# Routing ahead of a mixture of experts: the router on the transposed residual, one-hot and gather ahead of the pair weights

**Trace summary.** How to read it: one execution, slowest core, us unless ns; L and a number is a source line. 1 busy time by engine, 2 the same in 40 slices (tenths; PEclk the granted TensorE clock), 3 DMA queues, 4 the chain that set the end, 5 groups by cost and what they waited for, 6 DMA issues and landing times.

```text
span 1735.0 us, 28396 instructions
## 1 busy us (share of the span) xinstructions
PE 1704.2 (98%) x9640; PEld 1482.5 (85%) x9640; DVE 1353.2 (78%) x1448; ACT 1170.2 (67%) x1361; POOL 54.9 (3%) x75
## 2 busy tenths in 40 slices
PE   8999999999999999989999999999999999999997
PEld 8988999999989888968888888888888888888886
DVE  6775575455457754779899999999998999999997
ACT  5565644444444665458887888787888878888876
POOL 3000000000000000010000000000000000000200
PEclk9999999999999999999999999999999999999999
DMA  9544466666656433799999999999999999999993
GB/s 338 181 113 116 132 235 190 185 185 191 183 164 197 122 110 112 246 370 393 378 375 385 373 385 375 368 397 375 364 396 371 382 379 376 383 379 367 371 382 123
DMA packets 169325, 496.53 MB, mean 286 GB/s; under 512 B 15152, under 2 KB 17216, under 8 KB 168752
## 3 DMA queue, kind: packets, MB, share of 16 engines
q1 hardware_dynamic: 165024, 480.57, 77.3%
q0 software_dynamic: 4240, 15.14, 2.7%
HBM read 482.54 MB, written 13.11 MB: 286 GB/s over the span
## 4 chain that ended last, share of the span: by engine, by line
PE 92%; ACT 3%; DVE 3%; issue 1%; DMA 0%; POOL 0%; ACTq 0%; POOLq 0%; DVEq 0%
PE ps L1815 86%; PE ps L2243 1%; ACT probs L1095 1%; PE ps L2053 1%; PE ps L2036 1%; PE ps L2023 1%; DVE wlo L1290 1%; PE ps L2025 0%; ACT probs L1087 0%; PE ps L2250 0%; ACT whi L962 0%; PE ps L1867 0%; DVE row_max L1496 0%; DVE probs L1518 0%; DVE probs L1491 0%
## 5 line engine op out<-in xcount | busy, mean ns | idle before, releaser
L1290 DVE TENSOR_TENSOR wlo<-raw,whi 128x1024 fp32r<-128x1024 f32 (+1 forms) x768 | 913.8, 1219 | 273.4 <-ACT whi L962 246.5
L962 ACT ACTIVATE whi<-raw 128x1024 fp32r<-128x1024 f32 (+1 forms) x768 | 801.9, 1058 | 310.0 <-PE ps L1815 297.2
L1815 PE MATMUL ps<-whi,xg_hi 128*128 128x512 f32 x896 | 352.5, 393 | 3.0 <-DVE xg_lo L1704 1.9
L1815 PE MATMUL ps<-wlo,xg_hi 128*128 128x512 f32 x896 | 349.6, 390 | 0.0
L1815 PE MATMUL ps<-whi,xg_lo 128*128 128x512 f32 x896 | 349.4, 390 | 0.0
L1815 PE MATMUL ps<-hT_hi,whi 128*128 128x256 f32 x896 | 258.9, 289 | 3.0 <-ACT gates L972 3.0
L1815 PE MATMUL ps<-hT_lo,whi 128*128 128x256 f32 x896 | 253.4, 283 | 0.0
L1815 PE MATMUL ps<-hT_hi,wlo 128*128 128x256 f32 x896 | 253.3, 283 | 0.0
L1815 PEld LDWEIGHTS ps<-whi,xg_hi 128*128 128x128 f32 x896 | 168.6, 188 | 37.5 <-DVE wlo L1290 3.6
L1815 PEld LDWEIGHTS ps<-wlo,xg_hi 128*128 128x128 f32 x896 | 168.6, 188 | 35.6
L1815 PEld LDWEIGHTS ps<-whi,xg_lo 128*128 128x128 f32 x896 | 168.7, 188 | 34.1
(11 more groups left out here) (334 smaller groups left out, 2042.0 us busy)
## 6 DMA issues: line engine op xcount, KB each, us to landing
raw<-in_w_down_exp SPq DMA_DIRECT2D x216, 512.0 KB, 5.7
raw<-in_w_gate_exp SPq DMA_DIRECT2D x210, 512.0 KB, 5.5
raw<-in_w_up_exp SPq DMA_DIRECT2D x120, 512.0 KB, 5.5
raw<-in_w_in SPq DMA_DIRECT2D x72, 512.0 KB, 3.7
vM<-in_w_up_exp SPq DMA_DIRECT2D x56, 512.0 KB, 5.7
kM<-in_w_up_exp SPq DMA_DIRECT2D x48, 512.0 KB, 6.3
raw<-in_w_gate_dense SPq DMA_DIRECT2D x28, 512.0 KB, 3.8
raw<-in_w_up_dense SPq DMA_DIRECT2D x28, 512.0 KB, 3.7
```

The costliest lines, as they stand in the source:

```text
L962: s.activation(whi[n % SPLIT][:, 0:w], raw[tile(key)][:, 0:w], ACT.Copy).then_inc(chunk_hi, 1)
L1290: v.tensor_tensor(wlo[n % SPLIT][:, 0:w], raw[tile(key)][:, 0:w], whi[n % SPLIT][:, 0:w].bitcast(F32), ALU.subtract).then_inc(chunk_split, 1)
L1815: ins = mm(o, lhsT, rhs, start=start and i == 0, stop=stop and i == 2, skip_group_check=True)
```

**Old kernel.**

| what | value |
|---|---|
| time, median of 3 runs | 1740.71 us (1738.26 to 1742.66) |
| the profiled execution: its own time / its span | 1736.78 us / 1735.0 us |
| TensorE (PE) busy | 1704.2 us, 98% |
| VectorE (DVE) busy | 1353.2 us, 78% |
| ScalarE (ACT) busy | 1170.2 us, 67% |
| GpSimd (POOL) busy | 54.9 us, 3% |
| chain that ended last, by engine | PE 92%, ACT 3%, DVE 3%, issue 1% |
| HBM read / written | 482.54 MB / 13.11 MB, 286 GB/s over the span |

**Reference program.**

```python
x = x + mixed @ w_out[l]
h = rms_norm(x, g_ffn[l])              # y = x * rsqrt(mean(x*x) + eps) * g
# layer 1:
logits = h @ w_router[0]               # 1024 x 8
top_v, top_i = lax.top_k(logits, 2)
top_w = softmax(top_v)
# each token goes to its two experts; each expert's tokens are gathered,
# y = (silu(h_e @ w_gate[e]) * (h_e @ w_up[e])) @ w_down[e]   (3584 wide), times top_w
# and added back to x; then the last rms_norm
```

**Patch.**

- GpSimd multiplies the second layer's norm vector `g_ffn` into the router's weights, early in layer 0 (eight small loads and one product); their split moves behind that.
- The router takes the transposed residual x itself, not the normed rows. Since a token's factor `rstd` doesn't change its order of logits, it is applied only to the difference of its top two.
- The transposes of x's first column half stand among the last output products, those of the second half behind them; the router's products come in two halves. On VectorE the split of the first half stands ahead of the last addition to x, that of the second half between the first tile's norm and the second tile's.
- The norm is still made for the gather. Its split is in two halves, behind the pair difference and behind the one-hot, and GpSimd waits for both.
- The one-hot is made from the ranks directly, ahead of the number of turns, the table of routes and the pair weights; operations on masks and routes are fewer and wider; the counts' product stands behind the ranks', in another bank.
- The first expert chunks are split ahead of the routing (two on ScalarE, one on VectorE, the second behind the gather), and ScalarE reads the number of turns behind the gathered rows.

```diff
--- before.py
+++ after.py
@@ -879,6 +882,13 @@
             for l in range(DEPTH):
                 rstd_of(2 * l + 1)
                 load_gain(2 * l + 2, A["g_ffn"][l])
+                if l == 0:
+
+                    for k in range(KD):
+                        pool.dma_start(wr_gain[:, k:k + 1], A["g_ffn"][1, P * k:P * (k + 1)].unsqueeze(1)).then_inc(router_loaded, 16)
+                    pool.wait_ge(router_loaded, 16 * (KD + 1))
+                    nc.gpsimd.tensor_tensor(wr[:, :, :], wr[:, :, :], wr_gain.unsqueeze(2).to_broadcast([P, KD, EXPERTS]),
+                                            ALU.mult).then_inc(wr_scaled, 1)
 
                 pool.wait_ge(chunk_used, tl.after("chunk", ("qa", l, 3)))
@@ -897,13 +907,15 @@
                     nc.gpsimd.memset(slot_w[:, :], 0.0).then_inc(routing_constants, 1)
 
                     nc.gpsimd.memset(route[:, :, :], -1.0).then_inc(routing_constants, 1)
-                    nc.gpsimd.iota(token[:, :], pattern=[[P, NT]], base=0, channel_multiplier=1,
-                                   allow_small_or_imprecise_dtypes=True).then_inc(routing_constants, 1)
+                    pool.wait_ge(routing_constants, 3)
+
+                    nc.gpsimd.iota(route[:, :, 3:3 + 2 * NT:2], pattern=[[0, 2 * EXPERTS + 1], [P, NT]], base=0,
+                                   channel_multiplier=1, allow_small_or_imprecise_dtypes=True).then_inc(routing_constants, 1)
...
+                    nc.gpsimd.iota(iotaS[:, :], pattern=[[1, SLOTS]], base=1, channel_multiplier=0,
@@ -915,7 +927,7 @@
             pool.dma_start(normed_rows.rearrange("(t p) d -> p t d", p=P), normed).then_inc(rows_stored, 16)
             pool.wait_ge(rows_stored, 16)
 
-            pool.wait_ge(normed_split, 1)
+            pool.wait_ge(normed_split, 2)
             pool.wait_ge(hT_split, tl.after("hT_split", ("hT", 3, 3)))
             nc.gpsimd.memset(y_rows, 0.0).then_inc(y_cleared, 1)
             pool.wait_ge(y_cleared, 1)
@@ -1141,14 +1158,19 @@
                 if l == 0:
                     for key in late_k[0:2]:
                         hi_of(key)
+                if l:
+                    for key in moe_loop[0:AHEAD]:
+                        hi_of(key, 0)
                 for half in range(2):
                     for t in range(NT):
                         eng.wait_ge(x_added, tl.after("x_added", ("out", l, half, t)))
                         square(x, half, t)
+                    if l:
+                        transposed_part(("hT", 2 * l + 1), half)
                 if l == 0:
                     for key in late_k[2:4] + dense_first[0:2]:
                         hi_of(key)
-                transposed(("hT", 2 * l + 1))
+                    transposed(("hT", 2 * l + 1))
@@ -1194,12 +1216,13 @@
                         hi_of(key)
 
 
-            s.activation(normed_hi[:, :, :], normed, ACT.Copy).then_inc(normed_hi_ready, 1)
             copy_out(("router",), logitsT[:, :], ps[2][0:EXPERTS, 0:TOK])
+            eng.wait_ge(norm_done, NT * 5)
+            for half in range(2):
+                cols = slice(512 * half, 512 * (half + 1))
+                s.activation(normed_hi[:, :, cols], normed[:, :, cols], ACT.Copy).then_inc(normed_hi_ready, 1)
             eng.wait_ge(diff_ready, 1)
             s.activation(pair_e[:, :], pair_d[:, :], ACT.Exp).then_inc(ratio_ready, 1)
-            eng.wait_ge(turns_ready, 1)
-            turns = s.value_load(turns_i[0:1, 0:1], min_val=EXPERTS, max_val=2 * EXPERTS)
...
-            turn_starts(0)
             gathered_hi()
+            eng.wait_ge(turns_ready, 1)
+            turns = s.value_load(turns_i[0:1, 0:1], min_val=EXPERTS, max_val=2 * EXPERTS)
             with s.Fori(0, turns) as e:
@@ -1560,22 +1589,32 @@
                     if n and l == 0:
                         for key in late_k[0:2]:
                             lo_of(key)
+                    if n and l:
+                        lo_of(moe_loop[0], 0)
                     for t in range(NT):
                         wait_full(eng, ("out", l, n, t))
                         cols = x[:, t, 512 * n:512 * n + 512]
                         v.tensor_tensor(cols, area(("out", l, n))[:, 512 * t:512 * (t + 1)], cols,
                                         ALU.add).then_inc(x_added, 1)
                         if n and t == 0:
+                            if l:
+                                for i in range(2):
+                                    transposed_piece(("hT", 2 * l + 1), i)
                             norm_mean(2 * l + 2, 0)
-                norm_apply(2 * l + 2, 0, x, normed)
-                norm_mean(2 * l + 2, 1)
                 if l == 0:
+                    norm_apply(2, 0, x, normed)
+                    norm_mean(2, 1)
                     lo_of(late_k[2])
-                norm_apply(2 * l + 2, 1, x, normed)
-                if l == 0:
+                    norm_apply(2, 1, x, normed)
                     for key in late_k[3:] + dense_first[0:2]:
                         lo_of(key)
-                transposed(("hT", 2 * l + 1))
+                    transposed(("hT", 1))
+                else:
+                    norm_apply(4, 0, x, normed)
+                    for i in range(2, 4):
+                        transposed_piece(("hT", 3), i)
+                    norm_mean(4, 1)
+                    norm_apply(4, 1, x, normed)
@@ -1636,8 +1675,6 @@
                         add_down(1, half)
 
 
-            eng.wait_ge(normed_hi_ready, 1)
-            v.tensor_tensor(normed_lo[:, :, :], normed, normed_hi[:, :, :].bitcast(F32), ALU.subtract).then_inc(normed_split, 1)
             wait_full(eng, ("router_T",))
             eng.wait_ge(routing_constants, 8)
             v.tensor_copy(logits[:, :, :], ps[2][:, 0:NT * EXPERTS].rearrange("p (t n) -> p t n", t=NT)).then_inc(psum_free[2], 1)
@@ -1647,44 +1684,58 @@
             v.max_index(top_i[:, 0, :], top8[:, 0, :], logits[:, 0, :])
             step(v.max_index(top_i[:, 1, :], top8[:, 1, :], logits[:, 1, :]))
             step(v.tensor_copy(top_f[:, :, :], top_i[:, :, :]))
-            v.tensor_tensor(pair_d[:, :], top8[:, :, 1], top8[:, :, 0], ALU.subtract).then_inc(diff_ready, 1)
-            for r in range(2):
-                for t in range(NT):
-                    ins = v.tensor_scalar(hot[:, r, t, :], iota8[:, :], top_f[:, t, r:r + 1], None, ALU.is_equal)
+            for rank in range(2):
+                ins = v.tensor_tensor(hot[:, rank, :, :], iota8[:, :].unsqueeze(1).to_broadcast([P, NT, EXPERTS]),
+                                      top_f[:, :, rank:rank + 1].to_broadcast([P, NT, EXPERTS]), ALU.is_equal)
             step(ins)
             v.tensor_tensor(routed[:, :, :], hot[:, 0, :, :], hot[:, 1, :, :], ALU.add).then_inc(masks_ready, 1)
 
+
+            step(v.tensor_tensor(pair_d[:, :], top8[:, :, 1], top8[:, :, 0], ALU.subtract))
+            v.tensor_tensor(pair_d[:, :], pair_d[:, :], rstd[:, :], ALU.mult).then_inc(diff_ready, 1)
+
+            def normed_rest(half):
+                eng.wait_ge(normed_hi_ready, half + 1)
+                cols = slice(512 * half, 512 * (half + 1))
+                v.tensor_tensor(normed_lo[:, :, cols], normed[:, :, cols], normed_hi[:, :, cols].bitcast(F32),
+                                ALU.subtract).then_inc(normed_split, 1)
+
+            normed_rest(0)
+
+            wait_full(eng, ("rank",))
+            eng.wait_ge(masks_ready, 1)
+            both = logits[:, :, :].rearrange("p t e -> p (t e)")
+            step(v.scalar_tensor_tensor(both, ps[3][:, 0:NT * EXPERTS], 1.0, routed[:, :, :].rearrange("p t e -> p (t e)"),
+                                        ALU.add, ALU.mult))
+            for t in range(NT):
+                ins = v.tensor_scalar(onehot_next[:, t, :], iotaS[:, :], logits[:, t, 0:1], None, ALU.is_equal)
+            ins.then_inc(routed_sem, 1)
+            normed_rest(1)
+
+            eng.wait_ge(psum_full[2], tl.after("psum_full2", "counts"))
+            step(v.tensor_reduce(most[:, :], ps[2][:, NT * EXPERTS:(NT + 1) * EXPERTS], AX.X, ALU.max))
+            step(v.tensor_scalar(turns_f[:, :], most[:, :], SLOTS + 0.5, float(EXPERTS), ALU.is_gt, ALU.mult))
+            step(v.tensor_scalar(turns_f[:, :], turns_f[:, :], float(EXPERTS), None, ALU.add))
+            v.tensor_copy(turns_i[:, :], turns_f[:, :]).then_inc(turns_ready, 1)
+
+            by_turn = logits[:, :, :].rearrange("p t e -> p e t")
+            for turn in range(2):
+                v.tensor_scalar(route[:, EXPERTS * turn:EXPERTS * (turn + 1), 0:NT], by_turn, float(SLOTS * turn),
+                                None, ALU.subtract)
             eng.wait_ge(ratio_ready, 1)
             step(v.tensor_scalar(pair_d[:, :], pair_e[:, :], 1.0, None, ALU.add))
             step(v.reciprocal(pair_w[:, 0, :], pair_d[:, :]))
             step(v.tensor_tensor(pair_w[:, 1, :], pair_w[:, 0, :], pair_e[:, :], ALU.mult))
-            for t in range(NT):
```

(124 more changed lines are left out.)

**Effect.** Change in run time: +0.49%.

| | before | after |
|---|---|---|
| time, median | 1740.92 us | 1749.13 us |
| lowest to highest | 1737.02 to 1747.83 us | 1747.24 to 1751.46 us |
| span of the profiled execution | 1735.0 us | 1747.9 us |

The ratio is 1.0049, with a 95% interval of 1.0037 to 1.0060: the change makes the kernel slower by 8.2 us. The profiled execution of before lies 4 us under its median, so the two profiles are 12.9 us apart; about 1.5 of that is there at the first norm of x in layer 0 (25.94 against 24.41 us), ahead of what the change adds in that layer, and 1.4 still in layer 1. So the extra loads and the product in layer 0 cost nothing that shows.

The account below looks back on a forecast made before the run. The prediction took the store of zeros to the expert rows, not the routing, as the bound: 3 us for the later norm, less 1 for the drained queue, plus 1.3 for the clock, 3.3 us more, 1744.0 us, range 1739.5 to 1747.5.

Parts of the forecast that it names:

- The bound: Ahead of chunk four: the store of zeros to the expert rows, not the routing, ends last; ScalarE waits until 771.50 us.
- The later norm: Second tile's norm, where the store's chain starts: behind transposes, two subtractions and part of the router, about 3 us later.
- the landing: DMA queue of the norm's rows and zeros: having drained more of its weights, it may give 1 us back.
- The 1.3 us foreseen for the clock: TensorE: the longer idle time likely exposes a spell of slow clock, about 1.3 us more.
- The other side: Zeros land as early as before or sooner, the routing's 5 us count: 1735.5 us; chance 0.10 faster by over 0.3%.
- the 5 us that the prediction saw in the routing: Routing path: without the wait and one weight subtraction, expert products may start near 761.5 us, 5 us earlier.

**Why the prediction was wrong.**

**The main cause.** The changed kernel is 8.2 us slower (1749.13 against 1740.92 us) because the store of zeros to the experts' rows lands later, and ScalarE's splits for the fifth and all later weight chunks of the first expert (chunk four, counting from zero) stand behind that landing. ScalarE gets past the wait for it at 782.69 us instead of 771.50, and TensorE stands 12.19 us there, against 1.03 us before. With the zeros stored early from a buffer of their own, and all else of the change kept, the kernel took 1733.95 us, against 1735.07 us for the kernel before with the same early store.

**The bound was right.** The prediction said that this store, and not the routing, ends last, and that an earlier start of the expert products would only lengthen the stand at chunk four. The runs bear it out. With the late weight chunks held back, the first expert product came at 762.73 us, 3.75 us earlier than before the change, and TensorE stood 7.29 us in front of chunk four.

**The later norm was right in size.** Its estimate was 3 us. The last addition to x ends 2.34 us later in the profile, of which 1.43 us are there long before the change acts, so the eight transposes among the output products cost 0.9 us; the split of the second half, now ahead of the second norm, brings 2.3 us more. The norm is 4.66 us later in all, 3.2 us of it the change's.

**The step that failed is the landing.** The prediction took 1 us off, since a queue that had drained more of its weights would carry the rows and zeros sooner. It looked at when the prefetch would be done and not at what releases the next chunks: three wait for the router's product, and a fourth, behind them, for the split of the first chunk. The change makes the router and that split earlier and the norm later, so the order in the queues turned over. The queue had indeed drained (156 GB/s at 750 to 752 us, against 344 at 748 to 750 us before, when the rows were issued), and was filled again. Four chunks of 512 KB were issued from 749.79 us on and the norm's rows at 753.02 us, where before the rows went at 748.04 us and three chunks at 751.44 us. The rows took 10.0 us to land instead of 5.8, and the zeros, beside three more chunks issued from 767.70 us on, 18.3 instead of 16.2: 6.3 us more instead of 1 us less. With those chunks and all behind them held back until the zeros had landed, the landings took 5.4 and 13.8 us and the kernel 1740.62 us, level with before. So with no weight chunks beside them the landings take 2.8 us less than before, the sign that the prediction gave the term; the chunks turned it round. The size of 1 us was worked out from no row.

The Trainium skill, DMA: Bandwidth & Descriptors, section Queues, rings and completion order, says that a DMA engine takes turns between the queues that have work, a packet at a time. The rows' 10.0 us beside four chunks and 5.4 us without them agree with that.

**The ledger.** From profile to profile: 1.4 us from the beginning of the execution, 0.9 transposes, 2.3 order on VectorE, 0.3 constants on GpSimd (the rows are issued 4.98 us later, the norm 4.66), 4.2 landing of the rows, 2.0 landing of the zeros, and 1.7 from chunk four to the end, where the clock is low up to 789.7 us. That makes 12.8 of the 12.9 us between the spans; the medians are 8.2 us apart, since the profiled execution of before was 4 us under its median. The 1.3 us foreseen for the clock answers to this 1.7: at half clock the 3.6 us from chunk four on do the work of 1.8, by estimate.

**The other side.** The way in which the change would have come out faster, with the zeros as early as before, needed zeros that nothing waits for and a clock that stays up. The prediction saw a longer idle time and a spell of slow clock behind it, but not that the clock would fall ahead of the gather: at half clock the 32 products of the gather go at 0.21 us each, against 0.11 us before, and the first expert product came at 767.26 us and not near 761.5. With the early store and 13 dummy products where TensorE idled, it came at 760.85 us and the kernel took 1730.09 us, 5.0 us under the kernel before with the same early store (1735.07 us). That is about the 5 us that the prediction saw in the routing; the dummies are not part of the change.

**What to carry to other kernels.**

Follow the wait that ends a stage back through every engine and queue, stores and clearing included, before counting what a faster path in it is worth; the longest wait in a view of one engine may be a store that nothing in the computation reads yet. A change of order also moves what other queues are waiting for: for each signal that comes earlier, look up which transfers it releases, and which transfer on the path they now precede. Initial values such as zeros can be stored long before they are needed, from a buffer of their own: here the early store took 17.9 us to land, beside other loads, and nothing waited for it.

**What the runs showed of the hardware.**

A 1 MB store to HBM landed in 5.4 us on nearly empty queues and in 10.0 us with four loads of 512 KB issued 3.2 to 1.1 us ahead of it (10.2 us in both other runs with that order); a store of 4.5 MB took 13.8 us alone and 18.3 us with three such loads issued 3.4 to 7 us behind it. TensorE's granted clock went to 0.50 (1.2 GHz) at 755 to 756 us, after two idle gaps of 1.41 and 1.48 us, while in the kernel before it held at 1.00 (2.4 GHz) through gaps of 2.07, 1.05 and 1.07 us between 742 and 749 us and fell only at 767 us, behind another gap of 1.95 us. In another run with the gaps of the changed kernel (1.41 and 1.51 us) it did not fall there; and in the kernel before with the early store it fell at 745 us, behind the same gap of 2.07 us that left it up without. What decides it these runs don't tell.
